# A hybrid SSM and attention block on eight cores: residual with 256 columns in a row per partition half, output stored by column halves

**Profile.** How to read it: one execution, slowest core, us unless ns; L and a number is a source line. 1 busy time by engine, 2 the same in 40 slices (tenths; PEclk the granted TensorE clock), 3 DMA queues, 4 the chain that set the end, 5 groups by cost and what they waited for, 6 DMA issues and landing times.

```text
span 464.3 us, 7483 instructions; the slowest of 8 cores (458.4 to 464.3 us)
## 1 busy us (share of the span) xinstructions
PE 453.5 (98%) x3016; PEld 335.4 (72%) x3016; DVE 246.8 (53%) x477; ACT 176.6 (38%) x314; POOL 11.3 (2%) x25
## 2 busy tenths in 40 slices
PE   8999999999999999999999999999999999999985
PEld 8877777888877777777786777777767765666642
DVE  0678673753478668478577666563567442111000
ACT  4744631555535436344444434342435131000001
POOL 0320000000000000000000000000000000000000
PEclk9999999999999999999999999999999999999998
DMA  7999936654865225225334599997885699999992
GB/s 212 275 292 337 319 107 218 182 181 149 229 212 172 101 92 181 92 101 172 121 107 141 161 289 321 339 301 241 222 258 175 199 311 336 345 326 320 342 348 83
DMA packets 30273, 103.41 MB, mean 223 GB/s; under 512 B 3408, under 2 KB 5232, under 8 KB 30240
## 3 DMA queue, kind: packets, MB, share of 16 engines
q1 hardware_dynamic: 28352, 101.45, 68.1%
q0 software_dynamic: 384, 0.78, 1.1%
q10 hardware_dynamic: 1504, 0.72, 0.7%
HBM read 102.67 MB, written 0.26 MB: 222 GB/s over the span
## 4 chain that ended last, share of the span: by engine, by line
PE 88%; DMA 5%; DVE 3%; issue 2%; ACT 1%; DVEq 0%; ACTq 0%
PE bank L1465 23%; PE bank L1412 21%; PE bank L1415 10%; PE bank L1489 7%; DMA raw<-in_weights 4%; PE bank L1494 3%; PE bank L1522 2%; PE bank L1694 2%; PE bank L1642 2%; PE bank L1665 2%; PE bank L1505 2%; PE bank L1622 2%; PE bank L1682 2%; PE bank L1629 1%; PE bank L1427 1%
## 5 line engine op out<-in xcount | busy, mean ns | idle before, releaser
L1412 PE MATMUL bank<-h_both,whi 128*128 128x512 f32 x432 | 105.7, 397 | 0.0
L1412 PEld LDWEIGHTS bank<-h_both,whi 128*128 128x128 f32 x432 | 79.3, 188 | 19.2 <-issue 1.9
L1134 DVE SCALAR_TENSOR_TENSOR grp<-bank,vec,grp 128x511 f32<-128x511 f32 (+2 forms) x72 | 53.8, 748 | 60.8 <-ACT grp L729 59.1
L898 DVE TENSOR_TENSOR raw_low<-raw,whi 128x1024 fp32r<-128x1024 f32 x53 | 64.3, 1218 | 28.2 <-ACT whi L600 28.1
L600 ACT ACTIVATE whi<-raw 128x1024 fp32r<-128x1024 f32 x53 | 55.7, 1054 | 30.2 <-PE bank L1494 26.9
L1415 PE MATMUL bank<-h_both,raw_low 128*128 128x512 f32 x216 | 53.5, 390 | 0.0
L1415 PEld LDWEIGHTS bank<-h_both,raw_low 128*128 128x128 f32 x216 | 40.5, 188 | 8.6
L729 ACT ACTIVATE grp<-bank,vec 128x512 f32<-128x512 f32 x24 | 18.7, 778 | 69.2 <-issue 37.7
L1465 PE MATMUL bank<-raw,h_own 128*64 128x256 f32 x320 | 43.4, 392 | 0.0
L1489 PE MATMUL bank<-whi,h_both 128*128 128x512 f32 x128 | 31.8, 401 | 0.0
L1465 PE MATMUL bank<-raw,uf 128*64 128x256 f32 x256 | 30.0, 383 | 1.7 <-DMA raw<-in_weights 1.7
(11 more groups left out here) (269 smaller groups left out, 538.5 us busy)
## 6 DMA issues: line engine op xcount, KB each, us to landing
raw<-in_weights SPq DMA_DIRECT2D x188, 512.0 KB, 9.9
x_all<-in_x SPq DMA_DIRECT2D x4, 512.0 KB, 8.0
raw<-in_weights SPq DMA_DIRECT2D x2, 256.0 KB, 16.2
cst<-in_consts POOLq DMA_DIRECT2D x1, 278.0 KB, 9.5
mask<-in_consts POOLq DMA_DIRECT2D x1, 256.0 KB, 10.3
g_final<-in_g_final ACTq DMA_DIRECT2D x2, 128.0 KB, 11.5
x_own<-in_x ACTq DMA_DIRECT2D x2, 128.0 KB, 7.0
w<-in_w POOLq DMA_DIRECT2D x1, 192.0 KB, 12.1
```

The costliest lines, as they stand in the source:

```text
L898: V.tensor_tensor(w_lo[:], arrival(UNITS[n])[0][:], w_hi[:].bitcast(F32), ALU.subtract).then_inc(wlo_ready, 1)
L1134: ins = V.scalar_tensor_tensor(grp[:, j, back:S], acc(p)[:, 0:S - back], vec[:, tap:tap + 1], grp[:, j, back:S], ALU.mult, ALU.add)
L1412: T.matmul(acc(p)[:], w_hi[:, k * P:(k + 1) * P], part[:, k, :], start=(k == 0 and n == 0), stop=False)
```

**Starting point.**

| | before |
|---|---|
| median of 3 runs | 465.68 us (465.07 to 466.13) |
| profiled execution: time | 466.17 us |
| its span, slowest core (core 5) | 464.3 us |
| spans of the eight cores | 458.4 to 464.3 us |
| TensorE busy | 453.5 us (98%) |
| VectorE / ScalarE busy | 246.8 us (53%) / 176.6 us (38%) |
| HBM read | 102.67 MB, 222 GB/s over the span |

**Task.**

```python
mixed = (g_ssm * y_ssm + g_att * y_att).astype(x.dtype)
x = x + mixed @ w_o

h = rms_norm(x, g_norm_mlp)
x = x + jnp.square(jax.nn.relu(h @ w_up)) @ w_down
...
return rms_norm(x, g_norm_final)
```

**Change tried.** The residual tile is laid out so that half e of a 512-column block holds 256 columns in a row (`c=QTR`, QTR = 256) in place of two pieces of 128. `x_own` and `g_final` are loaded in that layout, the matmuls of the output and down projections take their columns so (`width=QTR`; all other `own_chunk` calls keep P), and `h_scaled` puts the transposed residual into the old order of channels for `hf`. The store is split by column block b: each queue stores 256 columns of all 128 partitions. SyncE stores the columns that VectorE scales, behind VectorE alone (`n_scaled` 4); ScalarE's queue stores the columns that ScalarE scales, behind ScalarE alone (`out_ready` 1).

```diff
--- before.py
+++ after.py
@@ -505,10 +505,11 @@
 
         def half_columns(rows, e):
 
-            return rows.rearrange("t (q e c) -> t q e c", e=2, c=P)[:, :, e, :]
-
-        def out_rows(e):
-            return half_columns(out[:, :], e)
+            return rows.rearrange("t (b e c) -> t b e c", e=2, c=QTR)[:, :, e, :]
+
+        def out_columns(b):
+
+            return out[:, 2 * QTR * b:2 * QTR * (b + 1)].rearrange("t (e c) -> e t c", e=2)
 
         block = ctx.enter_context(nc.Block())
 
@@ -542,8 +543,8 @@
                         sp.dma_start(where[:, cols], a["weights"][i][:, cols]).then_inc(last_loaded if k == 0 else loaded, 16)
                 else:
                     sp.dma_start(where[:], a["weights"][i]).then_inc(loaded, 16)
-            sp.wait_ge(out_ready, 2)
-            sp.dma_start(out_rows(0), xn[0:OWN, :].rearrange("p (q c) -> p q c", c=P)).then_inc(out_stored, 16)
+            sp.wait_ge(n_scaled, 4)
+            sp.dma_start(out_columns(0), xn[:, 0:QTR]).then_inc(out_stored, 16)
             sp.wait_ge(out_stored, 32)
 
         @block.gpsimd
@@ -820,7 +821,7 @@
                     act.wait_ge(chunk_done, DONE[I_ATT[1][3]])
                     A(zs[:, 0:512], bank[4][:], ACT.Copy).then_inc(att_copied, 1)
                     for e in range(2):
-                        act.dma_start(x_own[e * OWN:(e + 1) * OWN, :].rearrange("p (q c) -> p q c", c=P),
+                        act.dma_start(x_own[e * OWN:(e + 1) * OWN, :].rearrange("p (b c) -> p b c", c=QTR),
                                       half_columns(a["x"][FIRST:S, :], e)).then_inc(late_loaded, 16)
                 if g:
                     square_y(g - 1)
@@ -845,7 +846,7 @@
                         exp(2 * g + 1, e)
                 if g == 4:
                     for e in range(2):
-                        act.dma_start(g_final[e * OWN:(e + 1) * OWN, :].rearrange("p (q c) -> p q c", c=P),
+                        act.dma_start(g_final[e * OWN:(e + 1) * OWN, :].rearrange("p (b c) -> p b c", c=QTR),
                                       half_columns(a["g_final"].to_broadcast([OWN, D]), e)).then_inc(late_loaded, 16)
 
             xo_copy(GROUPS - 1)
@@ -881,8 +882,8 @@
             act.wait_ge(n_rstd, 1)
             act.wait_ge(n_scaled, 3)
             A(xn[:, QTR:2 * QTR], x1g[:, QTR:2 * QTR], ACT.Copy, scale=norm[:, 5:6]).then_inc(out_ready, 1)
-            act.wait_ge(out_ready, 2)
-            act.dma_start(out_rows(1), xn[OWN:P, :].rearrange("p (q c) -> p q c", c=P)).then_inc(out_stored, 16)
+            act.wait_ge(out_ready, 1)
+            act.dma_start(out_columns(1), xn[:, QTR:2 * QTR]).then_inc(out_stored, 16)
 
         @block.vector
         def _(dve):
@@ -1338,8 +1339,10 @@
 
                 k = slice(4 * half, 4 * half + 4)
                 dve.wait_ge(x1_turned, half + 1)
-                V.tensor_tensor(hf[:, k, :], twice(bank[2 + half][:, 0:256]),
-                                vec[:, V_GMLP + 4 * half:V_GMLP + 4 * half + 4].unsqueeze(2).to_broadcast([P, 4, OWN]), ALU.mult).then_inc(hf_ready, 1)
+                V.tensor_tensor(hf[:, k, :].rearrange("p (e j) n -> p e j n", e=2),
+                                bank[2 + half][:, 0:256].rearrange("p (j e n) -> p e j n", j=2, e=2),
+                                vec[:, V_GMLP + 4 * half:V_GMLP + 4 * half + 4].rearrange("p (e j) -> p e j", e=2).unsqueeze(3)
+                                .to_broadcast([P, 2, 2, OWN]), ALU.mult).then_inc(hf_ready, 1)
 
             dve.wait_ge(late_loaded, 64)
             residual(0, P_WO, I_WO + 5, x_own, 0.5)
@@ -1372,7 +1375,7 @@
             dve.wait_ge(n_rms, 1)
             V.reciprocal(norm[:, 5:6], norm[:, 4:5]).then_inc(n_rstd, 1)
             dve.wait_ge(n_rstd, 1)
-            V.tensor_scalar(xn[:, 0:QTR], x1g[:, 0:QTR], norm[:, 5:6], None, ALU.mult).then_inc(out_ready, 1)
+            V.tensor_scalar(xn[:, 0:QTR], x1g[:, 0:QTR], norm[:, 5:6], None, ALU.mult).then_inc(n_scaled, 1)
 
         @block.tensor
         def _(pe):
@@ -1449,7 +1452,7 @@
                     mm = T.matmul(acc(pc)[:, 0:EXT], c_lo[:, k * P:(k + 1) * P], h_ext[:, 0, k, :], start=False, stop=(k == KT - 1))
                 mm.then_inc(chunk_done, 1)
 
-            def own_chunk(i, to, st, k0, start, stop):
+            def own_chunk(i, to, st, k0, start, stop, width=P):
 
 
                 where, loaded, count = arrival(i)
@@ -1460,16 +1463,16 @@
                 for k in range(2):
                     if i == CHUNKS - 1 and k:
                         pe.wait_ge(loaded, count)
-                    cols = where[:, 512 * k:512 * k + 512].rearrange("p (j e c) -> p j e c", e=2, c=P)
+                    cols = where[:, 512 * k:512 * k + 512].rearrange("p (j e c) -> p j e c", e=2, c=width)
                     for e in range(2):
-                        mm = T.matmul(to[e * OWN:(e + 1) * OWN, :].rearrange("p (j c) -> p j c", c=P), st[:, k0 + k, :], cols[:, :, e, :],
+                        mm = T.matmul(to[e * OWN:(e + 1) * OWN, :].rearrange("p (j c) -> p j c", c=width), st[:, k0 + k, :], cols[:, :, e, :],
                                       start=(start and k == 0), stop=(stop and k == 1), skip_group_check=True)
                 mm.then_inc(chunk_done, 1)
 
-            def own_acc(i, p, st, k0, start, stop):
+            def own_acc(i, p, st, k0, start, stop, width=P):
                 if start:
                     free(p)
-                own_chunk(i, acc(p)[:, 0:QTR], st, k0, start, stop)
+                own_chunk(i, acc(p)[:, 0:QTR], st, k0, start, stop, width)
 
             def own_between(i, event, n):
 
@@ -1867,7 +1870,7 @@
                     for kb in range(2):
                         if b == 0 and kb == 0:
                             pe.wait_ge(mf_ready, half + 1)
-                        own_acc(I_WO + 4 * half + 2 * b + kb, P_WO + b, mf, 4 * half + 2 * kb, half == 0 and kb == 0, half == 1 and kb == 1)
+                        own_acc(I_WO + 4 * half + 2 * b + kb, P_WO + b, mf, 4 * half + 2 * kb, half == 0 and kb == 0, half == 1 and kb == 1, width=QTR)
                         if half == 0 and b == 1 and kb == 0:
                             mix_turn(1)
 
@@ -1917,7 +1920,7 @@
                         free(P_DOWN + 1)
                         pe.wait_ge(n_scaled, 1)
                         T.matmul(acc(P_DOWN + 1)[:, 0:QTR], ident, x1[:, QTR:2 * QTR], start=True, stop=False, skip_group_check=True)
-                    own_acc(I_DOWN + 16 * b + kb, P_DOWN + b, uf, 2 * kb, b == 0 and kb == 0, kb == 15)
+                    own_acc(I_DOWN + 16 * b + kb, P_DOWN + b, uf, 2 * kb, b == 0 and kb == 0, kb == 15, width=QTR)
                     if b == 0 and kb == 1:
                         up_turn(7)
                     if b == 1 and kb == 13:
```

**Outcome.** Run time went up by 1.0%.

| | before | after |
|---|---|---|
| median, 6 runs each on one chip | 465.14 us (464.8 to 466.13) | 470.21 us (469.05 to 470.46) |
| after / before | | 1.0103, 95% interval 1.0092 to 1.0114 |
| spans of the eight cores, profiled execution | 458.4 to 464.3 us | 464.0 to 468.1 us |
| ScalarE queue issues its store, slowest core | 460.88 us | 459.70 us |
| from there to the end of the span, eight cores | 3.34 to 3.45 us | 8.39 to 8.64 us |

What follows compares the result with a forecast made beforehand. The prediction took the kernel's end to be bound by weight arrival and the matmuls using them, followed by a serial tail. Only the store's landing counted, -0.3 us, giving 465.4 us, range 464.4 to 466.4.

Steps and rivals of the forecast that it cites:

- the store's landing: Final output store: 128 pieces of 1,024 B per queue in place of 256 of 512 B, landing 3.0 to about 2.7 us.
- the split of the waits: Before the final store: SyncE issues 0.15 us sooner, but ScalarE's later half and store set the end, so no gain.
- the matmuls keep their time: Output and down projections: one run of 256 columns read in place of two of 128, mean of 383 ns unchanged.
- The reordered multiply that makes `hf`: The two hf multiplies: same size, another order of reading, counted as 0.
- The strongest way to a slower kernel: hf multiply and matmul reads each cost a few tens of ns, store gains nothing: about 466.8 us; slower given 0.14.

**Why the prediction was wrong.**

The prediction was 465.4 us, no change that can be told, with 470.21 us measured. **The main cause is the shape of the store: it runs on two of the sixteen DMA engines, so its data take 6.5 to 6.8 us in place of 1.3 to 1.5.** Written as `out_columns(b)`, the output's side of the transfer is (2 halves, 64 tokens, 256 columns), so its slowest dimension has size 2. During the store 0.13 to 0.14 of the DMA engines were busy at 26 to 48 GB/s in each full stretch of 1 us, against a share of 0.67 and 0.45 in the only two stretches that the store before needed, and the time from ScalarE's store issue to the end went from 3.34 to 3.45 us to 8.39 to 8.64 us on the eight cores. With each of these stores cut into two of 64 partitions, nothing else changed, the kernel took 466.52 us beside 466.4 us for the kernel before (ratio 1.0002, interval 0.9989 to 1.0014). With the store of the kernel before rewritten so that the two halves are slowest, in its old layout and with its old waits, it took 471.80 us (ratio 1.0116, interval 1.0097 to 1.0136).

Point by point:

- That the store's landing would fall from 3.0 to about 2.7 us, for having 128 pieces of 1,024 B in place of 256 of 512 B: this is the step that failed. It counted pieces and their size, and took for granted that they would be spread over the engines as before. The new form of the store has fewer engines: from issue to the end it took 8.4 to 8.6 us, 5.1 us more, where the term in the sum was -0.3 us. The larger pieces alone go the way that was guessed, by less: with the new layout but the store by partition halves the landing was 2.9 us in place of 3.0, and the total did not move (466.24 us beside 466.4 us).
- That the split of the waits gains nothing by itself, since ScalarE's half is the later one: borne out. SyncE issued 0.15 us before ScalarE's queue (459.55 and 459.70 us), which still waits for its own scaling. In the kernel with split waits and the store cut in two, issue to end was 3.15 to 3.24 us, with the new layout and the old waits and store 3.20 to 3.34 us; the totals do not tell the two apart.
- That the matmuls keep their time: borne out, 381 ns after and 383 ns before in the down projection. The reordered multiply that makes `hf` took 424 ns, 423 before.
- The strongest way to a slower kernel was looked for in the matmul reads and that multiply, 466.8 us, a price for which no sum was given. It was in the store: the wrong term was doubted.

The size of the miss is the length of the data. The two stores hold 256 KB, 262,144 B. In the changed kernel these flow for 6.52 to 6.76 us, about 40 GB/s on average, in the kernel before for 1.33 to 1.48 us, 177 to 197 GB/s: 5.0 to 5.4 us more, which is the whole loss (counted from SyncE's issue, which comes 0.15 us before ScalarE's now). The average lies below the steady 48 GB/s of the two engines because the first three full stretches of 1 us went at 33, 39 and 26 GB/s; why they did is not known. The wait from the first issue to the first data (1.2 to 1.3 us) and the time behind the last data (0.7 to 0.8 us) did not change.

The Trainium skill, page "DMA: Bandwidth & Descriptors", section "Why a DMA increments its semaphore by 16 and not by 1", states the rule: the number of engines k is the largest up to 16 that divides the slowest dimension, size 1 left out, of both sides. By it the partition side offers 128 and the output's side 2, so k = 2; with 64 tokens slowest on the output's side, k = 16. The traces agree in both: a busy share of 0.13 to 0.14 with k = 2, and per queue and store 2 packets beyond the pieces with k = 2 and 16 with k = 16.

One rival the runs leave: every slow store also took all 128 partitions at once and every fast one 64. A store of 128 partitions in another order was not run. Against the number of partitions as the cause speak the weight loads of the kernel before, which take 128 partitions too and moved 284 to 416 GB/s with most of the engines busy, and the packet counts above.

Half the dose gives half the loss: with SyncE's store on sixteen engines and only ScalarE's on two, the kernel took 468.89 us, 2.5 us over the kernel before on the same chip, and 5.75 to 5.93 us from issue to end. So the price goes by what the two engines have to carry. It is no fixed cost of such a transfer: the kernel before with the halves slowest makes four such transfers in place of two, and lost 5.4 us and not twice 5.1. And it goes by bytes more than by pieces: that kernel has twice as many pieces of half the size, and its data flow for 6.7 to 6.8 us against 6.5 to 6.8.

One caution on reading spans: the slowest core of the changed kernel came to its store at 459.70 us, that of the kernel before at 460.88 us, each in one profiled execution. Over the cores of one profile this moment lies 4 to 6 us apart, and it follows the last packet of weights by 3.1 to 3.5 us on all cores but one (4.2 us), before and after the change. The time from issue to end varies by 0.3 us at most over the cores of a kernel, and is the number that isolates the store.

**What to carry to other kernels.**

Before a transfer's access pattern is rearranged, write down its dimensions on both sides, slowest first: a store of all 128 partitions whose DRAM side begins with a dimension of 2 went to two engines here, and cost 5.1 us at the very end of the kernel, where nothing hides it. Where the layout asks for such a dimension, issue one transfer for each of its values; two issues on a queue cost nothing that could be seen. In a trace, look at the DMA share while a transfer runs alone (two of 16 engines are 0.13) and at the packets beyond the pieces, before the pieces' size is blamed.

**What the runs showed of the hardware that was not expected.**

- At their steadiest two engines moved 48 GB/s with 1,024 B pieces and 44 GB/s with 512 B pieces, 24 and 22 GB/s each; over the whole store the difference is 0.2 us at most, core by core (6.5 to 6.8 us and 6.7 to 6.8 us). Losing 14 of 16 engines took the store's average rate from 177 to 197 GB/s down to about 40 GB/s.
- The stores of both queues went to the same two engines: with both in flight, the share stayed at 0.13 to 0.14. A second queue brought no further engines.
- The issue itself grew: ScalarE's store on two engines took 1.03 us to issue in the slowest core and up to 1.31 us in others, against 0.65 us on sixteen, though it had half the pieces. SyncE's store on two engines, issued 0.15 us earlier, took 0.67 us against 0.63. Why was not tried.
- Two issues of 64 partitions in a row on each queue took 1.16 to 1.18 us (SyncE) and 1.18 to 1.30 us (ScalarE) together, but from ScalarE's first issue to the end the kernel needed 3.15 to 3.24 us, no more than with one issue of 128 KB in the old form (3.34 to 3.45 us).
